# Weight loads after the feed-forward issued by the time their places come free, and a wait for the last weights ahead of the expert gathers

## What was changed

The halves up to the end of the feed-forward keep their order. All later halves are sorted by the count of multiplied halves at which their place is free, or, for the places with other data, by a count that stands for the moment when that data is gone (`GONE_AT`). `value 1` and the second halves of the slots in `DATA_GONE` now also wait for that data, since order alone no longer covers them. Ahead of the gathers, POOL waits until the last half of the stream (peer 7) has arrived. Nothing that is computed changes.

```diff
-def issue_order():
-    early = own_halves("x0", 4) + own_halves("query", 4)[:7]
-    order = []
-    for h in range(2 * NSLOT):
-        if h in early:
-            continue
-        order.append(h)
-        n, odd = divmod(h - (2 * W_FFN + 7), 4)
-        if odd == 0 and 0 <= n < len(early):
-            order.append(early[n])
-    return order
+def data_gone(h):
+    return [gone for (slot, half), gone in DATA_GONE.items() if h in slot_halves(slot)[half:]]
+
+GONE_AT = {("xn_transposed", 12): 2 * W_SECOND, ("x_stored", 16): 2 * W_SECOND + 1,
+           ("spectrum_product", 2): 2 * SLOT["output_gate", 2] + 2, ("y_spectrum", 2): 2 * SLOT["decay", 5] + 2,
+           ("keys_ready", 8): LAST_FULL + 1}
...
+def issue_order():
+    early = own_halves("x0", 4) + own_halves("query", 4)[:7]
+    order = []
+    for h in range(2 * W_SECOND):
+        order.append(h)
+        n, odd = divmod(h - (2 * W_FFN + 7), 4)
+        if odd == 0 and 0 <= n < len(early):
+            order.append(early[n])
+    rest = [h for h in range(2 * W_SECOND, 2 * NSLOT) if h not in early]
+    return order + sorted(rest, key=lambda h: max([free_from(h)] + [GONE_AT[gone] for gone in data_gone(h)]))
...
+            last = 2 * NSLOT - 1
+            pool.wait_ge(arrived[arrives_at(last)[0]], 16 * loads(last))
             for n, (table, k) in enumerate(GATHERS):
```

More of the change, by code:

```diff
@@ L89 @@
 DATA_GONE = {(("query", 3), 1): ("xn_transposed", 12), (("gate_b", 2), 0): ("x_stored", 16), (("gate_a", 3), 0): ("spectrum_product", 2),
-             (("value", 0), 0): ("y_spectrum", 2), (("peer", 2), 0): ("keys_ready", 8)}
+             (("value", 0), 0): ("y_spectrum", 2), (("value", 1), 0): ("y_spectrum", 2), (("peer", 2), 0): ("keys_ready", 8)}
 def slot_halves(slot):
@@ L111 @@
 PLACE = places()
-def issue_order():
-    early = own_halves("x0", 4) + own_halves("query", 4)[:7]
-    order = []
-    for h in range(2 * NSLOT):
-        if h in early:
-            continue
-        order.append(h)
-        n, odd = divmod(h - (2 * W_FFN + 7), 4)
-        if odd == 0 and 0 <= n < len(early):
-            order.append(early[n])
-    return order
-ISSUED = issue_order()
+def data_gone(h):
[3 more added lines that the diff above has]
+           ("keys_ready", 8): LAST_FULL + 1}
 def free_from(h):
-    before = [n for n in ISSUED[:ISSUED.index(h)] if PLACE[n] == PLACE[h]]
+    before = [n for n in range(h) if PLACE[n] == PLACE[h]]
     if before:
@@ L142, in free_from @@
     return 2 * W_SECOND + (PLACE[h] in zone(2, 3))
-def data_gone(h):
-    return [gone for (slot, half), gone in DATA_GONE.items() if h == slot_halves(slot)[half]]
+def issue_order():
[8 more added lines that the diff above has]
+    return order + sorted(rest, key=lambda h: max([free_from(h)] + [GONE_AT[gone] for gone in data_gone(h)]))
+ISSUED = issue_order()
 TOGETHER = ([[p] for p in range(RING)] + [[p, p + 1] for p in range(RING, ZONE, 2)]
```

## What the kernel has to compute

```python
h = h + hybrid_mixer(rmsnorm(h, norm_mix_g), w_in, ...)   # hyena, decay, gates, branches, w_out
h = h + peer_ffn(rmsnorm(h, norm_ffn_g), w_q, subkeys, u_tab, v_tab)

def block(xb):                                            # inside peer_ffn
    qh = (xb @ w_q).reshape(T, 8, 2, 128)                 # the last weights of the stream: "peer" 0 to 7
    s = jnp.einsum('thpc,hpnc->thpn', qh, sk)
    s1, i1 = lax.top_k(s[:, :, 0], 16)
    s2, i2 = lax.top_k(s[:, :, 1], 16)
    cand_s, cand_i = ...                                  # 16 x 16 sums of scores, and their experts
    top_s, pos = lax.top_k(cand_s, 16)
    experts = jnp.take_along_axis(cand_i, pos, axis=-1)
    u, v = u_tab[experts], v_tab[experts]                 # rows of 1024 float32
    act = jax.nn.gelu(jnp.einsum('td,thkd->thk', xb, u)) * softmax(top_s)
    return jnp.einsum('thk,thkd->td', act, v)
```

## The kernel as it stood

| what | us |
|---|---|
| time, median of 3 runs | 705.68 (703.25 to 705.75) |
| the profiled execution's own time | 700.48 |
| its span, slowest core (core 3) | 698.7 |
| spans of cores 0 to 7 | 698.3, 692.7, 696.4, 698.7, 690.0, 683.8, 688.0, 692.7 |
| granted TensorE clock, mean of core 3 | 0.893 |
| PE / DVE / ACT / POOL busy, core 3 | 562.3 / 357.7 / 302.8 / 398.6 |
| DMA, core 3 | 164.37 MB, mean 235 GB/s |
| PE's waits for weights in `big`, core 3, 480 to 700 us | 5.6 in 4 |
| first gather on POOL, cores 0 to 7 | 566.5, 566.9, 566.8, 570.2, 577.7, 570.1, 573.1, 575.7 |
| ACT's copy of the second query product, cores 0 to 7 | 600.5, 572.9, 600.6, 592.1, 581.6, 575.0, 577.7, 579.5 |

### Its profile

How to read it: one execution, slowest core, us unless ns; L and a number is a source line. 1 busy time by engine, 2 the same in 40 slices (tenths; PEclk the granted TensorE clock), 3 DMA queues, 4 the chain that set the end, 5 groups by cost and what they waited for, 6 DMA issues and landing times.

```text
span 698.7 us, 10245 instructions; the slowest of 8 cores (683.8 to 698.7 us)
## 1 busy us (share of the span) xinstructions
PE 562.3 (80%) x4060; PEld 430.9 (62%) x4060; DVE 357.7 (51%) x739; ACT 302.8 (43%) x501; POOL 398.6 (57%) x224
## 2 busy tenths in 40 slices
PE   1998999999999999999999999999778560132335
PEld 1776798986988888888866678889545230010111
DVE  1444555815565566665764236599730055393430
ACT  2653675745556556555666446556312000210010
POOL 1977653273889888887954656586000027245540
PEclk9999999999999999999999999999979775555555
DMA  8696723273786787767744599869999979949993
GB/s 229 207 299 229 211 70 114 61 227 105 208 293 218 240 236 244 239 207 252 234 153 150 191 283 315 278 202 275 337 318 326 340 249 311 338 130 330 330 317 116
DMA packets 44415, 164.37 MB, mean 235 GB/s; under 512 B 5248, under 2 KB 5648, under 8 KB 43344
## 3 DMA queue, kind: packets, MB, share of 16 engines
q1 hardware_dynamic: 32592, 116.75, 53.4%
q0 software_dynamic: 11344, 44.36, 19.4%
q10 hardware_dynamic: 432, 2.62, 1.0%
HBM read 162.53 MB, written 1.18 MB: 234 GB/s over the span
## 4 chain that ended last, share of the span: by engine, by line
PE 63%; DMA 14%; DVE 8%; issue 5%; ACT 5%; POOL 2%; another core or an unknown queue 2%; SPq 0%; DVEq 0%; POOLq 0%; ACTq 0%
PE ps L1200 61%; DMA big<-in_peer_v,big 5%; DMA ring<-in_stream 3%; DMA big<-in_stream 3%; POOL big L519 2%; DMA own_ints<-in_own_ints 1%; DMA big<-in_peer_u,big 1%; ACT ring_hi L1718 1%; PE ps L1494 1%; DVE ps L2209 1%; DVE big L1178 1%; DVE big L2214 1%; PE ps L1341 0%; DVE big L2236 0%
## 5 line engine op out<-in xcount | busy, mean ns | idle before, releaser
L1264 POOL TENSOR_TENSOR ring_lo<-ring,ring_hi 128x1024 fp32r<-128x1024 f32 x128 | 312.5, 2462 | 146.5 <-ACT ring_hi L1718 145.9
L1200 PE MATMUL ps<-big 128*32 128x256 f32 (+12 forms) x1388 | 149.5, 420 | 97.3 <-DMA big<-in_peer_v,big 32.5
L1200 PE MATMUL ps<-h_both,ring_hi 128*128 128x512 f32 (+1 forms) x800 | 219.5, 346 | 1.8 <-DVE h_both L1993 1.8
L1200 PEld LDWEIGHTS ps<-big 128*32 128x32 f32 (+5 forms) x1388 | 74.6, 145 | 159.8 <-issue 74.3
L1200 PE MATMUL ps<-h_both,ring_lo 128*128 128x256 f32 x608 | 170.9, 281 | 0.0
L1718 ACT CAST ring_hi<-ring 128x1024 fp32r<-128x1024 f32 x128 | 132.5, 1051 | 83.9 <-DMA ring<-in_stream 83.6
L1200 PEld LDWEIGHTS ps<-h_both,ring_hi 128*128 128x128 f32 x800 | 137.9, 190 | 28.1 <-issue 8.9
L1200 PEld LDWEIGHTS ps<-h_both,ring_lo 128*128 128x128 f32 x608 | 115.3, 190 | 0.4
L1200 PE MATMUL ps<-ring_hi,h_both 128*128 128x512 f32 (+1 forms) x320 | 83.2, 346 | 0.9 <-ACT ring_hi L1718 0.7
L519 POOL DMA_INDIRECT big<-in_peer_u,big x32 | 30.2, 942 | 64.9 <-DVE big L1113 37.1
L1200 PEld LDWEIGHTS ps<-ring_hi,h_both 128*128 128x128 f32 x320 | 56.6, 193 | 10.4 <-issue 2.6
(11 more groups left out here) (295 smaller groups left out, 596.8 us busy)
## 6 DMA issues: line engine op xcount, KB each, us to landing
ring<-in_stream SPq DMA_DIRECT2D x144, 512.0 KB, 5.6
big<-in_stream SPq DMA_DIRECT2D x64, 512.0 KB, 8.7
late_ring<-in_stream SPq DMA_DIRECT2D x6, 512.0 KB, 19.1
high_ring<-in_stream SPq DMA_DIRECT2D x6, 512.0 KB, 17.6
big<-in_cmp_values POOLq DMA_DIRECT2D x2, 1024.0 KB
x<-in_x SPq DMA_DIRECT2D x2, 512.0 KB, 8.7
big<-in_fdecay POOLq DMA_DIRECT2D x1, 1024.0 KB
big<-in_w POOLq DMA_DIRECT2D x1, 1024.0 KB
```

Of the source, the lines that this page charges most:

```text
L1200: return nc.tensor.matmul(out, lhsT, rhs, start=start, stop=stop, skip_group_check=True)
L1264: P.tensor_tensor(rest_place(h), raw_place(h), rounded_place(h).bitcast(fp32), ALU.subtract).then_inc(S["split_lo"], 1)
```

## Timing with the edit

Faster: a run takes 1.4% less time than it did.

| | before | after |
|---|---|---|
| median of 10 runs, us | 705.06 (701.55 to 725.05) | 696.76 (690.37 to 723.51) |
| ratio, 95% interval | 1 | 0.9864 (0.9827 to 0.9900) |
| profiled execution, us | 700.48 | 702.93 |
| its span, slowest core | 698.7 (core 3) | 701.1 (core 1) |
| mean span of cores 0 to 3, many executions | 699.2 | 691.2 |

What follows compares the result with a forecast made beforehand. DMA bounds from about 480 us: last weights, then gathers. Core 4: 577.7 + 2 - 4 + 112 to 117 gives 688 to 693; slowest span 698.7 to about 689, time some 12 us less, 693 us, range 684 to 702.

Steps and rivals of the forecast that it cites:

- DMA-bound from 480 us to the end: From about 480 us to the end, DMA was taken as the bound: first the last weights, then 32 MB of gathers.
- the hole: Core 3, between gather halves: DMA share falls to 0.32, then 0.01 over 10 us; a loss of 8.4 us, expected to go.
- A tail of the weights stuck behind gathers: Core 3 after 570.2 us: last peer weights held in some DMA engines, second query copy only at 592.1 us.
- every core like core 4: With POOL's wait, late copies of cores 0, 2 and 3 go; core 4 needs 112.3 us from first gather to end.
- The price of holding the first gather: First gather held until the last weights are in: at most 3.9 us on core 4, counted as 2 net.
- The last weights 4 us earlier: Halves put into idle DMA ahead of 480 us land the last weights an estimated 4 us earlier.
- the idle DMA between 460 and 480 us: Idle DMA the new order was to fill with halves: 3.4 us between 460 and 480 us.
- The strongest way to the other side: A half waits for data gone later than assumed, ring halves behind stall PE; about 712 us; slower had chance 0.06.
- those that start last: Slowest cores after the change, reckoned on core 4: 688 to 693 us, slowest span about 689.

Runs made afterwards that it cites:

- the one attempt here: Changed kernel with the last half of query 3 and eight halves of gate_b issued behind hyena 5, 6 and 7 as before; ratio 0.9929 (0.9888 to 0.9970).

## Review

### Why the prediction was right, and where it was not

**The main cause.** The time fell from 705.06 to 696.76 us because cores 0 to 3, which end last, became 8.0 us shorter (mean span 699.2 to 691.2); cores 4 to 7 did not. The new issue order alone is enough for that: with it alone, cores 0 to 3 took 691.2 us and the time was 0.9891 (0.9844 to 0.9938) of before. POOL's wait alone shortened cores 0 to 3 by 5.8 us (ratio 0.9959, not clear of 1), and on top of the order it shortened their mean span by nothing that was measured.

What the order does there is seen in three profiles, one of the kernel before and two of the order alone, all means of cores 0 to 3. Counted from the transposes of norm2, PE's last peer product ends 2.0 us earlier and the first gather comes 1.4 us earlier (205.3 and 203.9 us). From the first gather to the end it takes 124.4 us, 128.9 before: ACT copies the second query product 6.7 us after PE has made it, 19.1 before, and DMA idles 2.3 us less between 600 and 630 us. In these profiles the copy is late by at most 2.3 us on the five cores where PE's last product ended up to 3.7 us after the first gather, and by 5.6 to 29.9 us on the seven where it ended 4.2 us after it or later. That the order shortens the delays by moving cores over this border is a reading of the rows that was not tested, and the border is not sharp: with the wait alone a copy came 5.5 us late on a core where PE ended 1.9 us after the first gather. The stretch before the norm2 transposes, which the change leaves as it was, was 2.2 us longer in the profiles of the order alone, and their spans are therefore only 3.8 us shorter, 692.7 against 696.5 us. The two stretches behind it make up 6.0 of the 8.0 us; so few profiles do not locate the rest.

**DMA-bound from 480 us to the end: right on cores 4 to 7, and on cores 0 to 3 but for the hole.** The share of DMA on core 3 of the kernel before was 0.97 to 1.00 from 480 to 566 us. Over 600 to 630 us it was 0.99 to 1.00 on cores 4 to 7, and 0.59 to 0.71 on cores 0 to 3. On cores 4 to 7 the span ended 112 to 117 us after the first gather in the kernel before and 113 to 118 us after it with the new order, with the wait or without.

**"A tail of the weights stuck behind gathers" makes the second query copy late: wrong.** PE had finished with all weights at 576.9 us on core 3 and at 570.7 us on core 0, and ACT copied 15.1 and 29.9 us later. What is late is the release of ACT (and of DVE, step by step) on cores 0 to 3 while a burst of 24 gathers is being issued and for some microseconds behind. With POOL held to four outstanding gathers in the kernel before, copies came within 2.1 us and DVE's chain of steps to the second experts took 10.8 us again (18.9 on core 1 before). The remedy worked on the copy all the same, since it puts the copy ahead of the burst.

**The wait makes "every core like core 4", where the copy comes 3.9 us after the first gather and DMA has no hole: half right.** It did move the copy to within 0.7 us of PE's end on all cores of the change. But on cores 0 to 3 DVE's chain then ran inside the burst and took 15.4 to 21.0 us for 10.9, so the second experts were ready 41 us after the first gather (47 before, 29 to 33 on cores 4 to 7 before). Of 10.5 us that DMA idled between 600 and 630 us on the mean of these cores, 4.7 are left. I had counted all 8.4 us of core 3's hole as won. The cores 0 to 3 still take 5.6 us more than cores 4 to 7 (14.3 before).

**The price of holding the first gather, "at most 3.9 us", 2 net: right for the wait alone, too low on top of the order.** On cores 4 to 7 the wait alone cost 1.5 us (2.5 against before on the same chip), but the change takes 5.6 us more than the order alone does. There it does not show in the time. But the wait delays the gathers of cores 0 to 3 as well: in the profiles their first gather comes 208.1 us after the norm2 transposes with the whole change and 203.9 with the order alone, and from it to the end it takes 121.9 and 124.4 us. That is a likely reason why the two halves of the change do not add up.

**The last weights 4 us earlier: an earlier end, but not clearly of that size, and by a sum I had not made.** In the profiles, the stretch from the u transposes to the end of the last peer product fell from 137.0 us (mean of 8 cores) to 129.9 (32 cores of four profiles with the new order), but the stretch from the norm2 transposes to the u transposes, in the hyena stage, rose from 74.4 to 78.0: net 3.5 us. That sets them against one profile. With those of the wait alone and of the paced gathers, which have the old order too, the first stretch is 135.4 and the second 74.3 us on the mean of 24 cores, and the net is 1.8 us. It was not the idle DMA between 460 and 480 us that was filled, as I had it; that idle time grew on seven of eight cores.

**The strongest way to the other side, "the order blocks", so that halves behind one that waits for its data stall PE: it happened, at a smaller size.** In the profile of the change SyncE stood 8.6 to 9.4 us for the norm2 transposes, 4.3 to 10.7 us for the spectrum product and 2.9 to 5.3 us for the y spectrum, with other halves behind, and ACT's waits for ring halves between 365 and 445 us rose from 15.7 to 25.4 us on the mean of eight cores. The net of all that stayed a gain.

**The sum.** I forecast 693 us, some 12 us less; it came to 696.76 us, 8.3 us less by the medians and 9.6 by the ratio. The range held. My own terms took the slowest span down by 9.7 us only (698.7 to 689), which from 705.7 us gives 696; 693 us comes out only where they are taken off the profiled execution, a short one of 700.5 us, with some 2 us added for spread. The mis-sized terms are the hole (8.4 us counted, 5.8 won) and the hyena stage (nothing counted, 3.6 us lost). I had also put the end on cores 4 to 7, as those that start last; cores 0 to 3 still set it. That the time was near is in part luck: the order gave more than I allotted to it and the wait less.

### What to carry to other kernels

When two changes remove the same idle time, measure each alone: here the slowest of cores 0 to 3 took 702.4 us before, 696.4 with the order alone, 696.8 with the wait alone and 696.4 with both. Look at every core: the four that ended last had a delay that the other four never showed, and only they counted. Where transfers are sorted by when their place is free, it may pay to limit how many of them stand together ahead of transfers that are needed soon; the one attempt here only moved the cluster and lost 3.9 us on cores 0 to 3. An estimate of when data is gone should be checked by the waits of the issuing queue.

### What the runs showed of the hardware that I had not expected

On cores 0 to 3, engines are released late while a burst of 24 gathers is being issued, one each 1.2 us, and for some microseconds behind: up to 34.9 us of idle ACT ahead of a copy whose product was done 29.5 us before, up to 8.5 us ahead of a DVE step whose product PE had long made, and up to 2.6 us between dependent DVE steps that are otherwise 0.03 us apart. A busy DMA alone does not do it: on core 0 of the kernel before, DVE's steps from 604.4 us on ran undelayed at a DMA share of 1.02 and 0.77. In eight profiles, no core of 4 to 7 showed it; with four gathers outstanding at most, cores 0 to 3 showed it hardly at all (copy 2.1 us late at most). What is delayed, the semaphore's update, its reading or something the profile does not record, stays open, as does whether the depth of the queue or the pace of the issues brings it, and why it is these four cores: the others issue the same burst at the same pace; the releaser is given as "remote", "issue" or the true one. The Trainium skill, Advanced Engine Details and Errata, under Network/Comms, gives 50 to 100 ns for reading a semaphore from a sequencer. The 0.1 us from PE's end to the copy on cores 4 to 7 is in line with it; the 29.9 us on core 0 are far more than such a reading, and there the measurement decides.

The busy time of a gather on POOL says little of the transfer. It is 0.94 us, while the first dot product of core 3 in the kernel before began 7.5 us after the first gather (577.69 and 570.17). The Trainium skill, Perfetto Trace Analysis, under DMA Instruction — SWDGE (GPSIMD), says that the profile's end of such an instruction is the end of writing descriptors and not of moving data, and this trace agrees.
